# Feed-forward stage of a hybrid encoder step: each output product runs one input unit later, and the weight splits change their place in the queues

## The chip, the cores and the metric

The kernel runs on one core of a Trainium2 chip. The metric is the device time of one execution in microseconds (us), here a median of 3 runs. A core has engines that run side by side: TensorE (PE in the profile; its weight loads are PEld), VectorE (DVE), ScalarE (ACT), GpSimd (POOL) and SyncE (SP, which issues the loads here). Each engine takes its own instructions in the order written; engines wait for one another by semaphores.

## The reference

One layer of an encoder: three branches (a matrix memory, a causal convolution, cross-attention) on a normalised input, merged by gates, then a feed-forward block. Only the last part matters here:

```python
fa, fb = jnp.split(rms_norm(x, g_ffn_pre) @ w_ffn_in, 2, axis=-1)
x = x + rms_norm((jax.nn.silu(fa) * fb) @ w_ffn_out, g_ffn_post)
```

There are 1152 tokens (1024 of a prompt, 8 x 16 of later chunks), 1024 channels, and a hidden width of 2816. Everything is float32.

## The kernel before

**Products in three passes.** Float32 operands are split into a high part (a copy rounded to the fast float32 format, tiles with `_hi`) and a low part (what the rounding dropped, `_lo`). A product is three matmuls: high by high, high by low, low by high. A weight tile `w_raw` (128 x 1024, 512 KB) is loaded by SP (`load_job`), its high part is cast by ACT (`hi_job`, line 1876), its low part is subtracted by POOL (`lo_job`, line 1881). Each of these is called a job, and they have numbers in one sequence. There are four `w_raw` slots, and job n is loaded as soon as job n - 4 has its low part.

**Input units.** The hidden width is 22 tiles of 128. Tile m needs two input units: unit u = 2m gives `fa` of the tile in the PSUM banks 0 to 2, unit u = 2m + 1 gives `fb` in the banks 3 to 5. A unit (`in_unit`, line 1949) is 72 matmuls of 384 columns and begins with a wait for the low part of its own weight (`w_lo_done`, line 1950). The split weights of input units have two slots (`w_hi`, `w_lo`, slot u % 2), so that unit u + 1 can be split as soon as unit u - 1 is done.

**The gate.** After an even unit ACT reads its banks into `vb` (`evac`, line 2043, a tanh), DVE multiplies (line 2162). After the odd unit DVE multiplies again (line 2166), ACT casts `G_hi` (`g_hi`, line 2049) and POOL subtracts `G_lo` (`g_lo`, line 2105). There is one `vb`: the next `evac` waits for `G_lo`.

**Output products.** The 22 hidden tiles form six chunks of 3, 3, 4, 4, 4, 4 tiles (`CH`, with first tiles `BASE` = 0, 3, 6, 10, 14, 18). When a chunk is complete, `out_part` (line 1971) multiplies it by the matching rows of the output weight (`fo_hi`, `fo_lo`, the ROW jobs) for nine token tiles t, in banks 6 and 7 for even t and 3 and 4 for odd t. DVE adds each result into `Y_tok` (`collect`, line 2169). For t = 0 and 1 the last hidden tile of the chunk is kept back to the end of a first round over the others (lines 2008 to 2011). `out_after(u)` (line 1883) names the chunk that follows unit u. The ROW jobs of a chunk and its `G_hi` wait until all nine tiles of the chunk ahead are done (`fo_done`).

**The order in ACT's and POOL's queues** is written out by hand in the loops over u at lines 2077 and 2114. The jobs stand in the sequence IN(0), IN(1), ROW(0), IN(2), IN(3), ROW(1), and so on: IN(u) is the weight of input unit u, ROW(m) the output rows of hidden tile m.

Of the kernel before, what the change touches and what calls it, by code (L numbers as in the profile page):

```python
# [27 lines left out]
KT = D // P  # L28
# [11 lines left out]
FT = DFF // P  # L40
# [45 lines left out]
def hybrid_step(nc, a, o):  # L86
    ctx = ExitStack()
    with ctx:
# [506 lines left out]
        def thirds(t):  # L595
            return t.rearrange("p (c n) -> p c n", c=3)
# [1178 lines left out]
        U_F = U_BR + 3 * KT  # L1775
        CH, BASE = (3, 3, 4, 4, 4, 4), (0, 3, 6, 10, 14, 18)
        NC = len(CH)
        IN, ROW = 0, 1
        JOBS = []
        IN_JOB, ROW_JOB = {}, {}  # L1780
# [35 lines left out]
        def slot(t):  # L1816
            return Y[:, :, P * t:P * (t + 1)]

        def by_k(v):
            return v.rearrange("p (k c) -> p k c", k=KT)  # L1820

        def wo_banks(t):
            return 6 if t % 2 == 0 else 0
# [7 lines left out]
        def pair_by_k(b):  # L1831
            return PS[:, b:b + 2].rearrange("p n (k c) -> p (n k) c", k=4)
# [18 lines left out]
        def chunk_of(m):  # L1851
            return max(c for c in range(NC) if BASE[c] <= m)

        def job_raw(n):
            v = w_raw[:, n % RAW]
            return v if n >= U_F + KT and JOBS[n - U_F - KT][0] == IN else v.rearrange("p k c -> p (k c)")

        def job_parts(n):
            if n < U_F + KT:
                return wo_hi[:, n - U_F], wo_lo[:, n - U_F]  # L1860
            kind, m = JOBS[n - U_F - KT]
            if kind == IN:
                return w_hi[:, m % 2], w_lo[:, m % 2]
            return fo_hi[:, m - BASE[chunk_of(m)]], fo_lo[:, m - BASE[chunk_of(m)]]

        def hi_job(act, n):
            act.wait_ge(w_loaded[n % RAW], 16 * (n // RAW + 1))
            if n >= U_F + KT:
                kind, m = JOBS[n - U_F - KT]
                if kind == IN:  # L1870
                    act.wait_ge(w_used, U_F + m - 1)
                else:
                    act.wait_ge(wo_done, NT)
                    if chunk_of(m):
                        act.wait_ge(fo_done, NT * chunk_of(m))
            nc.scalar.copy(job_parts(n)[0], job_raw(n)).then_inc(w_hi_done, 1)  # L1876

        def lo_job(pool, n):
            pool.wait_ge(w_hi_done, n + 1)
            h_, l_ = job_parts(n)  # L1880
            nc.gpsimd.tensor_tensor(l_, job_raw(n), h_.bitcast(F32), ALU.subtract).then_inc(w_lo_done, 1)  # L1881

        def out_after(u):

            for c in range(NC):
                if u == (2 * BASE[c + 1] - 1 if c + 1 < NC else 2 * FT - 1):
                    return c
            return None

# [32 lines left out]
        def pe_ffn(pe):  # L1922
# [80 lines left out]
            for u in range(2, 2 * FT):  # L2003
                in_unit(u, (0, 1, 2), True)
                c = out_after(u)
                if c is not None:
                    last_k = CH[c] - 1
                    for t in range(2):
                        out_part(c, t, range(last_k))
                    for t in range(2):  # L2010
                        out_part(c, t, range(last_k, CH[c]))
                    for t in range(2, NT):
                        out_part(c, t, range(CH[c]))

        def act_ffn(act):
            def mix_his(t, h):
                act.wait_ge(part_done, 2 * KT + 4 * h + 4)
                if t > 1:
                    act.wait_ge(wo_done, t - 1)
                nc.scalar.copy(mix_hi[:, t % 2, 4 * h:4 * h + 4], Y[:, 4 * h:4 * h + 4, P * t:P * (t + 1)]).then_inc(m_hi, 1)  # L2020

            def square_y(t):
                act.wait_ge(wo_done, t + 1)
                nc.scalar.activation(slot(t), pair_by_k(wo_banks(t)), ACT.Square, accum_out=ss_y[:, t:t + 1]).then_inc(n_sy, 1)

            def square_x(t):
                act.wait_ge(n_xa, t + 1)
                nc.scalar.activation(slot(t), by_k(xb[:]), ACT.Square, accum_out=ss_x[:, t:t + 1]).then_inc(n_sx, 1)

            def scale_x(t):  # L2030
                act.wait_ge(n_px, t + 1)
                act.wait_ge(n_sx, t + 1)
                nc.scalar.activation(slot(t), by_k(xb[:]), ACT.Copy, scale=r_x[:, t:t + 1]).then_inc(n_xs, 1)

            def x_hi(t):
                act.wait_ge(n_gn, t + 1)
                nc.scalar.copy(A_hi[:, :, P * t:P * (t + 1)], slot(t)).then_inc(n_hi, 1)

            def evac(u):
                act.wait_ge(w_used, U_F + u + 1)  # L2040
                if u:
                    act.wait_ge(f_lo, u // 2)
                nc.scalar.activation(thirds(vb[:]), PS[:, 0:3, 0:TC], ACT.Tanh, scale=0.5).then_inc(f_th, 1)  # L2043

            def g_hi(m):
                act.wait_ge(f_g, m + 1)
                if chunk_of(m):
                    act.wait_ge(fo_done, NT * chunk_of(m))
                nc.scalar.copy(G_hi[:, m - BASE[chunk_of(m)]], vb[:]).then_inc(f_hi, 1)

            def y_square(t):
                act.wait_ge(y_acc, NT * (NC - 1) + t + 1)
                if t > 1:
                    act.wait_ge(y_sq, t - 1)
                else:
                    act.wait_ge(w_used, U_F + 2 * FT)
                nc.scalar.activation(y_junk[:, t % 2], Y_tok[:, t], ACT.Square, accum_out=ss_f[:, t:t + 1]).then_inc(y_sq, 1)

            for k in range(4):
                hi_job(act, U_F + k)  # L2060
            mix_his(0, 0)
            for k in range(4, KT):
                hi_job(act, U_F + k)
            mix_his(0, 1)
            hi_job(act, IN_JOB[0])
            hi_job(act, IN_JOB[1])
            for t in range(NT):
                if t + 1 < NT:
                    mix_his(t + 1, 0)
                    mix_his(t + 1, 1)  # L2070
                square_y(t)
                if t:
                    x_hi(t - 1)
                square_x(t)
                scale_x(t)
            x_hi(NT - 1)
            for u in range(2 * FT):
                if 0 < u < 2 * FT - 1:
                    hi_job(act, IN_JOB[u + 1])
                if u % 2 == 0:  # L2080
                    if u:
                        g_hi(u // 2 - 1)
                    evac(u)
                    hi_job(act, ROW_JOB[u // 2])
            g_hi(FT - 1)
            for t in range(NT):
                y_square(t)

        def pool_ffn(pool):
            def power_y(t):  # L2090
                pool.wait_ge(n_vy, t + 1)
                nc.gpsimd.tensor_tensor(r_y[:, t:t + 1], v_y[:, t:t + 1], minus_half[:, 0:1], ALU.pow).then_inc(n_py, 1)

            def power_x(t):
                pool.wait_ge(n_vx, t + 1)
                nc.gpsimd.tensor_tensor(r_x[:, t:t + 1], v_x[:, t:t + 1], minus_half[:, 0:1], ALU.pow).then_inc(n_px, 1)

            def y_power(t):
                pool.wait_ge(y_var, t + 1)
                nc.gpsimd.tensor_tensor(r_f[:, t:t + 1], v_f[:, t:t + 1], minus_half[:, 0:1], ALU.pow).then_inc(y_pow, 1)  # L2100

            def g_lo(m):
                pool.wait_ge(f_hi, m + 1)
                j = m - BASE[chunk_of(m)]
                nc.gpsimd.tensor_tensor(G_lo[:, j], vb[:], G_hi[:, j].bitcast(F32), ALU.subtract).then_inc(f_lo, 1)  # L2105

            for k in range(KT):
                lo_job(pool, U_F + k)
            lo_job(pool, IN_JOB[0])
            lo_job(pool, IN_JOB[1])  # L2110
            for t in range(NT):
                power_y(t)
                power_x(t)
            for u in range(2 * FT):
                if 0 < u < 2 * FT - 1:
                    lo_job(pool, IN_JOB[u + 1])
                if u % 2 == 0:
                    if u:
                        g_lo(u // 2 - 1)
                    lo_job(pool, ROW_JOB[u // 2])  # L2120
            g_lo(FT - 1)
            for t in range(NT):
                y_power(t)
# [208 lines left out]
```

## Time and profile before

| | us |
|---|---|
| median of 3 runs (lowest, highest) | 2810.96 (2810.66, 2811.33) |
| the profiled execution's own time | 2810.96 |
| its span (first to last instruction) | 2809.2 |
| TensorE matmul busy | 2687.1 (96%) |
| ScalarE busy | 624.5 (22%) |
| GpSimd busy | 651.1 (23%) |
| VectorE busy | 1088.2 (39%) |
| mean granted clock of TensorE | 0.987 of full speed |

Durations come from the one profiled execution, and sums are made against its span. The time of that execution is 1.8 us above the span. PEclk in the rows is the clock granted to TensorE as a share of full speed; 0.50 is the lower of the two levels. Matmul rows overlap one another in the pipeline, so the distance from start to start tells what one costs. An instruction's row ends with what kept its engine idle ahead of it, in brackets, if there was something.

### The profile page before, as it was taken

To read this page: it belongs to the slowest core of one execution; us is meant where nothing else is said; L and a number is where in the kernel's file an instruction comes from. 1 tells how busy PE (TensorE), PEld (TensorE's weight loads), DVE (VectorE), ACT (ScalarE), POOL (GpSimd) and SP (SyncE) were. 2 spreads that over 40 slices of the span, in tenths; PEclk is the share of its full clock that TensorE was granted. 3 is DMA by queue.
4 is the path that set the end of the run, shared out by engine and by line. 5 is a ranking of instruction groups with operands and counts; after the bars stand their busy time and mean duration, and the time that the engine had idled before them with its cause. 6 is when DMAs were issued, how large, how long until landed. Compare 5 with 4: busy or idle time off the path is not lost.

```text
span 2809.2 us, 37457 instructions
## 1 busy us (share of the span) xinstructions
PE 2687.1 (96%) x15080; PEld 2566.6 (91%) x15080; DVE 1088.2 (39%) x1334; ACT 624.5 (22%) x912; POOL 651.1 (23%) x332
## 2 busy tenths in 40 slices
PE   5899999999999999899998898999999999999998
PEld 5799999999999999898888887988989999989897
DVE  3320199999962222216643342345121111110115
ACT  3331111111113233205421141034211110201021
POOL 5421212222211221221201120140313231404131
PEclk9999999999999999999999999999999999999999
DMA  6422333334252223244474533442202020202013
GB/s 180 144 89 87 108 126 121 113 105 147 88 184 80 96 81 103 98 159 112 129 217 170 175 143 135 163 143 88 72 23 68 29 63 23 67 17 68 9 45 135
DMA packets 286828, 294.96 MB, mean 105 GB/s; under 512 B 11386, under 2 KB 250322, under 8 KB 286704
## 3 DMA queue, kind: packets, MB, share of 16 engines
q1 hardware_dynamic: 271800, 239.91, 27.5%
q10 hardware_dynamic: 14912, 53.48, 4.8%
q8 instruction: 75, 1.23, 0.2%
q14 instruction: 41, 0.34, 0.0%
HBM read 208.27 MB, written 85.55 MB: 105 GB/s over the span
## 4 chain that ended last, share of the span: by engine, by line
PE 49%; issue 38%; POOL 8%; DVE 2%; ACT 1%; DMA 1%; SPq 0%; POOLq 0%; DVEq 0%; ACTq 0%
PE PS L1966 19%; PE PS L261 11%; PE PS L1989 9%; POOL w_lo L253 7%; PE PS L1936 3%; PE PS L1531 1%; PE PS L1550 1%; PE PS L1206 1%; PE PS L1214 1%; PE PS L1172 1%; DVE x_T L536 0%; PE PS L1179 0%; DVE y_T L1369 0%; DMA stage<-in_state_conv 0%; PE PS L1167 0%
## 5 line engine op out<-in xcount | busy, mean ns | idle before, releaser
L261 PE MATMUL PS<-A_hi,w_hi 128*128 128x384 f32 x2496 | 574.0, 336 | 17.7 <-DVE A_lo L935 10.0
L261 PE MATMUL PS<-A_lo,w_hi 128*128 128x384 f32 x2496 | 571.7, 335 | 0.0
L261 PE MATMUL PS<-A_hi,w_lo 128*128 128x384 f32 x2496 | 571.0, 335 | 0.0
L253 POOL TENSOR_TENSOR w_lo<-w_raw,w_hi 128x1024 fp32r<-128x1024 f32 x120 | 306.8, 2559 | 1053.0 <-ACT w_hi L249 1053.0
L261 PEld LDWEIGHTS PS<-A_hi,w_hi 128*128 128x128 f32 x2496 | 446.7, 189 | 20.7 <-issue 17.3
L261 PEld LDWEIGHTS PS<-A_lo,w_hi 128*128 128x128 f32 x2496 | 447.1, 189 | 0.0
L261 PEld LDWEIGHTS PS<-A_hi,w_lo 128*128 128x128 f32 x2496 | 446.6, 188 | 0.0
L890 DVE SCALAR_TENSOR_TENSOR c_out<-ext,taps,c_out 128x1024 f32<-128x1024 f32 x480 | 424.0, 962 | 0.7 <-DVE c_out L890 0.7
L249 ACT CAST w_hi<-w_raw 128x1024 fp32r<-128x1024 f32 x120 | 126.4, 1053 | 1080.5 <-PE PS L261 1074.0
L1966 PE MATMUL PS<-A_hi,w_hi 128*128 128x384 f32 x1056 | 242.4, 334 | 2.8 <-POOL w_lo L1881 2.8
L1966 PE MATMUL PS<-A_lo,w_hi 128*128 128x384 f32 x1056 | 242.2, 334 | 0.0
L1966 PE MATMUL PS<-A_hi,w_lo 128*128 128x384 f32 x1056 | 242.1, 334 | 0.0
L1966 PEld LDWEIGHTS PS<-A_hi,w_hi 128*128 128x128 f32 x1056 | 188.1, 188 | 3.5 <-POOL w_lo L1881 3.1
L1966 PEld LDWEIGHTS PS<-A_lo,w_hi 128*128 128x128 f32 x1056 | 188.3, 188 | 0.0
L1966 PEld LDWEIGHTS PS<-A_hi,w_lo 128*128 128x128 f32 x1056 | 188.3, 188 | 0.0
L1881 POOL TENSOR_TENSOR fo_lo<-w_raw,fo_hi 128x1024 fp32r<-128x1024 f32 x22 | 52.9, 2405 | 420.0 <-ACT fo_hi L1876 420.0
L1881 POOL TENSOR_TENSOR w_lo<-w_raw,w_hi 128x1024 fp32r<-128x1024 f32 x44 | 106.3, 2419 | 146.4 <-ACT w_hi L1876 146.4
L2162 DVE SCALAR_TENSOR_TENSOR vb<-vb,PS 128x1152 f32<-128x1152 f32 x22 | 29.8, 1355 | 273.6 <-ACT vb L2043 273.6
L1989 PE MATMUL PS<-fo_hi,G_hi 128*128 128x512 f32 x396 | 123.0, 392 | 1.6 <-POOL G_lo L2105 1.6
L2043 ACT ACTIVATE vb<-PS 128x1152 f32<-128x1152 f32 x22 | 25.0, 1135 | 445.9 <-PE PS L1966 445.9
L1989 PE MATMUL PS<-fo_lo,G_hi 128*128 128x512 f32 x396 | 122.1, 389 | 0.0
L1989 PE MATMUL PS<-fo_hi,G_lo 128*128 128x512 f32 x396 | 122.0, 389 | 0.0
(289 smaller groups left out, 2795.6 us busy)
## 6 DMA issues: line engine op xcount, KB each, us to landing
proj_d<-stage ACTq DMA_DIRECT2D x80, 576.0 KB, 2.7
w_raw<-in_w_in SPq DMA_DIRECT2D x80, 512.0 KB, 4.2
w_raw<-in_w_ffn_in SPq DMA_DIRECT2D x44, 512.0 KB, 3.9
w_raw<-in_w_branch SPq DMA_DIRECT2D x24, 512.0 KB, 4.2
w_raw<-in_w_ffn_out SPq DMA_DIRECT2D x22, 512.0 KB, 3.5
glu<-proj_d SPq DMA_DIRECT2D x16, 576.0 KB, 5.9
gate_in<-proj_d SPq DMA_DIRECT2D x16, 576.0 KB, 6.3
part_d<-part_out SPq DMA_DIRECT2D x16, 576.0 KB, 4.7
```

The lines of the kernel that those rows point to most:

```text
L249: nc.scalar.copy(w_hi[:, s % SPLIT, 0:kt], w_raw[:, s, 0:kt]).then_inc(w_hi_done, 1)
L253: nc.gpsimd.tensor_tensor(w_lo[:, s % SPLIT, 0:kt], w_raw[:, s, 0:kt], w_hi[:, s % SPLIT, 0:kt].bitcast(F32), ALU.subtract).then_inc(w_lo_ ...
L261: last = nc.tensor.matmul(out, w[:, k], m(k, c), start=start and k == 0 and n == 0, stop=stop and k == kt - 1 and n == 2)
L890: steps.mark(nc.vector.scalar_tensor_tensor(out=c, in0=src, scalar=tap_scalar(w, k), in1=c, op0=ALU.mult, op1=ALU.add))
L1172: last = nc.tensor.matmul(PS[:, 0, P * h:P * (h + 1)], k_in[:, b, 2 * h + z], q_in[:, b, 2 * h + z], start=z == 0, stop=z == 1)
L1206: last = nc.tensor.matmul(PS[:, 4 + h, 0:E1], q_in[:, b, 2 * h + z], C_T[:, h, z], start=z == 0, stop=z == 1)
L1214: nc.tensor.matmul(PS[:, 2 * h + z, 0:E1], kw[:, h, P * z:P * (z + 1)], v1[:, h], start=True, stop=True).then_inc(ml_upd, 1)
L1881: nc.gpsimd.tensor_tensor(l_, job_raw(n), h_.bitcast(F32), ALU.subtract).then_inc(w_lo_done, 1)
L1936: last = nc.tensor.matmul(PS[:, b + z], m_, w_[:, k, 512 * z:512 * (z + 1)], start=k == 0 and n == 0, stop=k == KT - 1 and n == 2)
L1966: last = nc.tensor.matmul(PS[:, 3 * (u % 2) + c, 0:TC], w_[:, u % 2, k], m_[:, k, TC * c:TC * (c + 1)], start=k == 0 and n == 0, stop=k == ...
L1989: last = nc.tensor.matmul(PS[:, b + z], g_[:, k, P * t:P * (t + 1)], w_[:, k, 512 * z:512 * (z + 1)], start=k == 0 and n == 0, stop=k == C ...
L2162: nc.vector.scalar_tensor_tensor(out=thirds(vb[:]), in0=thirds(vb[:]), scalar=1.0, in1=PS[:, 0:3, 0:TC], op0=ALU.add, op1=ALU.mult).then_i ...
```

## The change

The output product of a chunk other than the last now follows the first input unit of the next chunk, and not the last unit of its own; DVE's `collect` moves with it, as both ask `out_after`. In the queues of ACT and POOL, turn u of the loop now splits the jobs from IN(u) up to the one ahead of IN(u + 1), where it split IN(u + 1) at its start and, in even turns, ROW(u / 2) after `evac`. IN(0) and IN(1) are split ahead of the loop as they were.

```diff
+        def jobs_for(u):
+
+            return [n for n in range(IN_JOB[u], IN_JOB[u + 1] if u + 1 < 2 * FT else U_F + KT + len(JOBS))]
+
         def out_after(u):

             for c in range(NC):
-                if u == (2 * BASE[c + 1] - 1 if c + 1 < NC else 2 * FT - 1):
+                if u == (2 * BASE[c + 1] if c + 1 < NC else 2 * FT - 1):
                     return c
             return None
@@ act_ffn
             for u in range(2 * FT):
-                if 0 < u < 2 * FT - 1:
-                    hi_job(act, IN_JOB[u + 1])
+                if u:
+                    for n in jobs_for(u):
+                        if n > IN_JOB[1]:
+                            hi_job(act, n)
                 if u % 2 == 0:
                     if u:
                         g_hi(u // 2 - 1)
                     evac(u)
-                    hi_job(act, ROW_JOB[u // 2])
             g_hi(FT - 1)
@@ pool_ffn
             for u in range(2 * FT):
-                if 0 < u < 2 * FT - 1:
-                    lo_job(pool, IN_JOB[u + 1])
-                if u % 2 == 0:
-                    if u:
-                        g_lo(u // 2 - 1)
-                    lo_job(pool, ROW_JOB[u // 2])
+                if u:
+                    for n in jobs_for(u):
+                        if n > IN_JOB[1]:
+                            lo_job(pool, n)
+                if u and u % 2 == 0:
+                    g_lo(u // 2 - 1)
             g_lo(FT - 1)
```

ACT's queue in the kernel before, from the evacuation of unit 2 (the first row) to past that of unit 4. `w_hi` is the cast of an input unit's weight, `fo_hi` that of a ROW job, `vb<-PS` the evacuation; x2 stands for two in a row:

```order
L2043 ACTIVATE vb<-PS 128x1152
L1876 CAST fo_hi<-w_raw 128x1024
L1876 CAST w_hi<-w_raw 128x1024 x2
L2049 CAST G_hi<-vb 128x1152
L2043 ACTIVATE vb<-PS 128x1152
L1876 CAST fo_hi<-w_raw 128x1024
L1876 CAST w_hi<-w_raw 128x1024 x2
```

The same stretch in the changed kernel, where the evacuation has line 2047 and the cast of `G_hi` line 2053:

```order
L2047 ACTIVATE vb<-PS 128x1152
L1876 CAST w_hi<-w_raw 128x1024
L1876 CAST fo_hi<-w_raw 128x1024
L1876 CAST w_hi<-w_raw 128x1024
L2053 CAST G_hi<-vb 128x1152
L2047 ACTIVATE vb<-PS 128x1152
L1876 CAST w_hi<-w_raw 128x1024
```

Behind the evacuation of unit 2 the two casts of the kernel before are those of units 4 and 5. In the changed kernel the first is that of unit 3 and the second that of unit 4: the cast for an odd unit now stands behind the evacuation of the even unit ahead of it.

DVE's queue before, from the gate of unit 4 (its two multiplications at lines 2162 and 2166) over the nine collects of chunk 0:

```order
L2162 SCALAR_TENSOR_TENSOR vb<-vb,PS 128x1152
L2166 SCALAR_TENSOR_TENSOR vb<-vb,PS 128x1152
L2175 COPY Y_tok<-PS 128x1024 x9
L2162 SCALAR_TENSOR_TENSOR vb<-vb,PS 128x1152
L2166 SCALAR_TENSOR_TENSOR vb<-vb,PS 128x1152
```

And in the changed kernel (lines 2167, 2171 and 2180):

```order
L2167 SCALAR_TENSOR_TENSOR vb<-vb,PS 128x1152
L2171 SCALAR_TENSOR_TENSOR vb<-vb,PS 128x1152
L2167 SCALAR_TENSOR_TENSOR vb<-vb,PS 128x1152
L2180 COPY Y_tok<-PS 128x1024 x9
L2171 SCALAR_TENSOR_TENSOR vb<-vb,PS 128x1152
```

The collects now stand between the two multiplications of the next hidden tile, and the output product on TensorE stands between its two input units.

## Rows read from the trace of the kernel before

**Rows 1.** The page: busy time by engine.
```profile
PE 2687.1 (96%) x15080; PEld 2566.6 (91%) x15080; DVE 1088.2 (39%) x1334; ACT 624.5 (22%) x912; POOL 651.1 (23%) x332
```

**Rows 2.** The chain that ended last, 1990 to 2809 us: by line; two pieces.
```profile
by line: PE PS L1966 64.6%; PE PS L1989 31.2%; issue 1.1%; POOL w_lo L1881 0.9%; POOL G_lo L2105 0.6%; DVE Y_tok L2184 0.3%; POOL fo_lo L1881 0.3%; ACT w_hi L1876 0.3%; DVE Y_tok L2188 0.2%; ACT fo_hi L1876 0.1%; POOLq L88 0.1%; POOL r_f L2
...
2302.56 49.26 PE PS L1989 x216
...
2650.05 99.86 PE PS L1966 x576
```

**Rows 3.** Waits of TensorE, 1970 to 2809 us: total, times, longest.
```profile
PE PS L1966 <- POOL w_lo L1881: 2.8, 1, 2.8
PE PS L1989 <- POOL G_lo L2105: 1.6, 2, 0.8
```

**Rows 4.** Timeline around the end of unit 2: start, us, engine, line, tiles.
```profile
2013.91 0.68 PE L1966 MATMUL PS<-A_hi,w_hi 128*128 128x384 f32 x3
2014.11 1.14 ACT L2043 ACTIVATE vb<-PS 128x1152 f32<-128x1152 f32 x1 [12.99 <-PE PS L1966]
...
2015.14 1.04 ACT L1876 CAST fo_hi<-w_raw 128x1024 fp32r<-128x1024 f32 x1
...
2015.35 1.35 DVE L2162 SCALAR_TENSOR_TENSOR vb<-vb,PS 128x1152 f32<-128x1152 f32 x1 [15.42 <-ACT vb L2043]
...
2016.08 1.05 ACT L1876 CAST w_hi<-w_raw 128x1024 fp32r<-128x1024 f32 x1
2016.26 2.41 POOL L1881 TENSOR_TENSOR fo_lo<-w_raw,fo_hi 128x1024 fp32r<-128x1024 f32 x1 [10.00 <-ACT fo_hi L1876]
...
2026.64 1.06 ACT L1876 CAST w_hi<-w_raw 128x1024 fp32r<-128x1024 f32 x1 [9.52 <-PE PS L1966]
...
2027.78 2.40 POOL L1881 TENSOR_TENSOR w_lo<-w_raw,w_hi 128x1024 fp32r<-128x1024 f32 x1 [6.75 <-ACT w_hi L1876]
```

**Rows 5.** Timeline at the wait ahead of unit 2.
```profile
1998.20 0.34 PE L1966 MATMUL PS<-A_hi,w_lo 128*128 128x384 f32 x1
...
1998.90 4.72 POOL L1881 TENSOR_TENSOR w_lo<-w_raw,w_hi 128x1024 fp32r<-128x1024 f32 x2
...
2001.32 0.79 PE L1966 MATMUL PS<-A_hi,w_hi 128*128 128x384 f32 x3 [2.78 <-POOL w_lo L1881]
```

**Rows 6.** Timeline in the output product of chunk 0, and its end.
```profile
2056.38 0.61 PE L1989 MATMUL PS<-fo_hi,G_lo 128*128 128x512 f32 x2
...
2057.81 0.73 PE L1989 MATMUL PS<-fo_hi,G_hi 128*128 128x512 f32 x2 [0.82 <-POOL G_lo L2105]
...
2085.60 1.23 DVE L2175 COPY Y_tok<-PS 128x1024 f32<-128x1024 f32 x1 [2.85 <-PE PS L1989]
...
2089.48 0.69 PE L1966 MATMUL PS<-A_hi,w_hi 128*128 128x384 f32 x3
```

**Rows 7.** Timeline: matmuls behind gaps of TensorE, and at speed again.
```profile
1255.72 0.30 PE L1217 MATMUL PS<-ident,y_T 32*128 32x32 f32 x2 [4.30 <-SPq L271]
...
1759.61 1.32 PE L261 MATMUL PS<-A_hi,w_hi 128*128 128x384 f32 x3 [4.33 <-POOL A_lo L1690]
...
1765.18 0.70 PE L261 MATMUL PS<-A_hi,w_hi 128*128 128x384 f32 x3
...
1876.57 0.72 PE L1936 MATMUL PS<-wo_hi,mix_hi 128*128 128x512 f32 x2 [3.57 <-DVE Y_lo L2128]
...
1881.01 0.63 PE L1936 MATMUL PS<-wo_hi,mix_hi 128*128 128x512 f32 x2
```

**Rows 8.** Stretches: length, busy by engine, PEclk, DMA share, GB/s.
```profile
1256.10:1263.00 6.90, 6.53 (x29) 6.30 (x30) 0.97 (x3) 0.00 (x0) 3.49 (x2) 0.51 0.01 2
...
1757.90:1764.80 6.90, 5.19 (x16) 5.20 (x17) 0.00 (x0) 0.00 (x0) 1.34 (x2) 0.51 0.62 220
...
1877.60:1881.00 3.40, 3.40 (x9) 2.63 (x9) 2.73 (x3) 0.00 (x0) 1.71 (x2) 0.53 0.80 238
...
2001.30:2005.00 3.70, 3.68 (x21) 3.68 (x22) 0.00 (x0) 0.00 (x0) 3.70 (x2) 1.00 0.83 235
```

**Rows 9.** The page: loads of input weights, count, KB, us to landing.
```profile
w_raw<-in_w_ffn_in SPq DMA_DIRECT2D x44, 512.0 KB, 3.9
```

## The prediction, made before the changed kernel was run

> **What bounds the kernel now.** I read the page's busy times first, then the chain for the stage that the change touches, then TensorE's waits there, and last the timeline around one unit. TensorE is busy for 96% of the span while ScalarE and GpSimd are at 22% and 23% [rows 1], so only what makes TensorE wait can cost much, and only TensorE's own waits can be won. In the feed-forward stage the chain is the input matmuls (line 1966, 64.6%) and the output matmuls (line 1989, 31.2%); all the splitting together is about 2% of it [rows 2]. Late in the stage one piece of 99.86 us holds the 576 matmuls of eight units without a break, so a unit takes 12.48 us, or 0.173 us a matmul; the output product of a chunk of four is 49.26 us for 216 matmuls, or 0.228 each [rows 2]. In the whole stage TensorE waits once for a split weight (2.8 us) and twice for `G_lo` (1.6 us together) [rows 3]. That is all there is to gain.
>
> **What the later output product removes.** The two waits for `G_lo` belong to the chunks of three tiles (0 and 1), whose first round is too short for the gate. In chunk 0 two matmuls start at 2056.38 and the next at 2057.81 [rows 6]. At the spacing of 0.228 us it would have been 2056.84, so the wait costs 0.97 us of starts, and the first matmuls behind a gap come 0.11 us slower (0.79 us for three against 0.68) [rows 4, 5]. One unit later `G_lo` is long there: twice 1.08 is 2.2 us gained. The chunks of four show no such wait. The moved product adds no wait of its own. Unit 7 now follows the product at once and needs the collect of tile 7, which ran at 2085.60 for 1.23 us, while the matmuls behind tile 8 started at 2089.48 [rows 6]: 2.6 us of cover. DVE's first collect now stands behind the first multiplication of the next gate, which ends 2.8 us behind the start of what follows the unit (2016.70 against 2013.91) [rows 4], ahead of the first tile's end at 30 matmuls of 0.228, or 6.8 us.
>
> **What the new place of the splits costs.** The split of an odd unit's weight was ahead of the evacuation: ACT cast it as soon as the unit two back had freed the slot, a whole unit (12.48 us) before use. Now the cast of IN(3) stands behind the evacuation of unit 2, which waits for all of unit 2. When unit 2 ends, TensorE has nothing: unit 3 begins with the wait for its low part. From the start that unit 3's first matmul had, 2013.91, the path is [rows 4]: to the evacuation's start 0.20 us (2014.11); to the start of the cast behind it 1.03 (2015.14); from a `w_hi` cast to POOL's subtraction 1.14 (2026.64 to 2027.78); from the start of a subtraction to the first matmul that waited for it 2.42 (1998.90 to 2001.32) [rows 5]. The sum is 4.79 us of later start. `G_hi` and the ROW job are not in this path: they stand behind it. POOL is free by then, its work for the unit before took some 5 us of 12.48.
>
> How many units pay it? Even units do not: IN(4) is cast right behind ROW(1) early in unit 3, with 12 us to go. Odd units behind an output product do not: evacuation, cast and subtraction (4.79 us) lie beside at least 162 matmuls of 0.228, or 37 us. These are units 7, 13, 21, 29 and 37. Unit 1 is split ahead of the loop. Left are 3, 5, 9, 11, 15, 17, 19, 23, 25, 27, 31, 33, 35, 39, 41 and 43: sixteen, and 16 x 4.79 = 76.6 us. The wait ahead of unit 2 stays, since the casts of ROW(0) and IN(2) and their subtractions keep their order. The end stays too: ROW(21) and the gate of unit 43 have the first round of the last chunk above them as before.
>
> What else is queued behind the late cast: ROW(m), IN(u + 1) and then `G_hi`. At a chunk's start ROW(m) waits for the end of the output product and IN(8) behind it, but it is then needed only after unit 7, in 12.48 us, against 2.2 us of casts and 4.8 of subtractions. The loads do not bind: SP's order is unchanged, an odd unit's load waits for the low part of the even job of the tile before, two units earlier, and lands 3.9 us behind its issue [rows 9].
>
> **A term that the instructions do not show: TensorE's clock.** A stall of 4.79 us between starts is about 4.6 us of idle engine. The trace has gaps of that size, and behind them the granted clock is at its lower level, 1.2 GHz. Behind the gap of 4.33 us the first 18 matmuls of 384 columns took 5.57 us (1759.61 to 1765.18) [rows 7] where 18 x 0.173 is 3.12: 2.45 us lost, with PEclk at 0.51 for 6.9 us [rows 8]. Behind the gap of 3.57 us, 12 matmuls of 512 columns took 4.44 us against 12 x 0.228, or 2.74: 1.7 us lost [rows 7], with 3.4 us at 0.53 [rows 8]. Behind a gap of 4.30 us the low clock lasted 6.9 us with TensorE busy for 6.53 [rows 7, 8]; for long matmuls that would be up to 3.3 us. Behind the gap of 2.78 us the clock stayed at 1.00 [rows 5, 8], and only the 0.11 us of the restart was paid. So a stall's second price lies between 0.1 and 3.3 us. I take 2.1, midway between the two rows with dense matmuls behind them, of which the nearer in length gives 2.45: the length of the low stretch plainly varies from gap to gap, and there are 16 to average over. 16 x 2.1 = 33.6 us.
>
> The Trainium skill, "TensorE: Matmul & The Clock Gate", section "What's actually happening", puts the penalty of the slow start at under 1% of a typical kernel's span. By that the term would stay below 28 us, and the sum would be below 2913 us.
>
> GpSimd's subtraction will start while DVE runs the gate's multiplication. In the trace that pair already ran together: POOL started at 2016.26, in the middle of DVE's 2015.35 to 2016.70, and took its usual 2.41 us [rows 4]. So nothing is added. The Trainium skill, "SBUF — State Buffer", section "SBUF: two separate sides", tells of a port pair that these two engines lock for a whole instruction; if that caught this pair, POOL would start at the end of the multiplication, 0.4 us later in each stall, and the sum would be 6.7 us higher.
>
> **The sum.** 2809.2 (span) + 76.6 + 33.6 - 2.2 = 2917.2 us, and with the 1.8 us by which the profiled execution's time is above its span, 2919 us. That execution has the median's time, 2810.96, so the change is +108 us, or 3.8%.
>
> **Rivals.**
> - The stalls come but the clock mostly holds or comes back faster than behind the two dense rows. For it speaks the gap of 2.78 us; against it that both dense gaps over 3.5 us paid. With 0.1 us a stall: 2809.2 + 76.6 + 1.8 - 2.2 + 1.8 = 2887 us; up to 2907 counts as this case.
> - The stalls cost more: the low clock lasts as behind the gap of 4.30 us (16 x (4.79 + 3.3) - 2.2 gives 2938 us), or the odd units behind an output product pay too (21 x 6.9 - 2.2 gives 2954 us). For the second speaks only that ACT then waits on `fo_done`; against it that this wait stands behind the cast which unit 7 needs.
> - Not slower: the one mechanism is that the split still gets done beside the even unit, so that nothing but the two `G_lo` waits changes, and the time is 2811 - 2 = 2809 us. It needs ACT to cast IN(u) before the evacuation of unit u - 1 is through. The order of the queue has it behind, and the rows show no ACT instruction out of its order. A single stall of 6.9 us would already outweigh the gain of 2.2.
> - The change doesn't do what it says: of the six products five move, and three of these (the chunks of four among the first five) had no wait to lose, so the gain is 2.2 us and not five times 1.1. This is in the sum.
>
> **Chances.** My forecast, sixteen stalls with the clock falling behind most of them (2907 to 2931 us): 0.79. Stalls at little clock cost (2885 to 2907): 0.10. More costly (2931 to 2960): 0.07. Not slower: 0.04. A difference under 0.2% (5.6 us) could not be told from none. From these: slower 0.96, the same 0.03, faster 0.01. The range of 2887 to 2938 us goes by the two bounds of the clock's price, 0.1 and 3.3 us in each of 16 stalls (2938 from 16 x (4.79 + 3.3) - 2.2).
>
> **What would show it.** In the profile of the changed kernel TensorE's wait for `w_lo` at the input matmuls should be 17 times, of 2.8 us once and about 4.6 us sixteen times, some 77 us in all, and the two waits for `G_lo` in the middle of the stage gone. In each stall ACT should show evacuation, then `w_hi` cast, then POOL its subtraction, with the matmul at its end. PEclk should be near 0.5 for 3 to 7 us behind most of the stalls and 1.00 elsewhere. ROW and even units should show no wait. If there are fewer stalls, or the odd units behind the products have one, the reading of the queues was wrong; if the stalls are right and the time is under 2907 or over 2931, the clock term was.

## The result and the profile after

| | before | changed |
|---|---|---|
| median, us (lowest to highest) | 2811.14 (2810.66 to 2811.91), 4 runs | 2919.20 (2918.54 to 2922.66), 4 runs |
| profiled span, us | 2809.2 | 2915.6 |
| mean granted clock | 0.987 | 0.971 |

The ratio is 1.0386, with a 95% interval of 1.0369 to 1.0405: 108 us slower. The forecast was 2919 us. The profiled execution of the changed kernel took 2917.35 us, a little less than the median, so the two spans differ by 106.4 us.

The page of the changed kernel has these busy times, against [rows 1]:

```profile
PE 2719.5 (93%) x15080; PEld 2594.4 (89%) x15080; DVE 1087.9 (37%) x1334; ACT 622.3 (21%) x912; POOL 653.4 (22%) x332
```

The instructions are the same in number. TensorE's busy time is 32 us longer, though it runs the same matmuls, and its share is lower. These are two losses: it works more slowly for a while, and it stands idle.

TensorE's waits in the feed-forward stage (total us, times, longest), against [rows 3]:

```profile
PE PS L1970 <- POOL w_lo L1881: 76.2, 17, 4.6
```

Seventeen waits for a split weight, where there was one. The two for `G_lo` are gone.

The timeline at the end of unit 2 (start, us, engine, line, tiles, in brackets the idle time ahead), against [rows 4]:

```profile
2013.34 0.34 PE L1970 MATMUL PS<-A_hi,w_lo 128*128 128x384 f32 x1
2013.72 1.13 ACT L2047 ACTIVATE vb<-PS 128x1152 f32<-128x1152 f32 x1 [13.01 <-PE PS L1970]
2014.74 1.04 ACT L1876 CAST w_hi<-w_raw 128x1024 fp32r<-128x1024 f32 x1
2014.95 1.35 DVE L2167 SCALAR_TENSOR_TENSOR vb<-vb,PS 128x1152 f32<-128x1152 f32 x1 [15.43 <-ACT vb L2047]
...
2015.86 2.36 POOL L1881 TENSOR_TENSOR w_lo<-w_raw,w_hi 128x1024 fp32r<-128x1024 f32 x1 [12.38 <-ACT w_hi L1876]
...
2018.27 0.69 PE L1970 MATMUL PS<-A_hi,w_hi 128*128 128x384 f32 x1 [4.59 <-POOL w_lo L1881]
```

Read from top to bottom it is one chain: the last matmul of unit 2, the evacuation, the cast of IN(3) that stands behind it in ACT's queue, POOL's subtraction, the first matmul of unit 3. POOL had been idle for 12.38 us; it did not wait because it was busy, it waited because the cast came late. That first matmul took 0.69 us where one takes 0.33. The granted clock says why (the stretch of 3.5 us behind this stall, in the columns of [rows 8]):

```profile
2018.20:2021.70 3.50, 3.43 (x11) 3.43 (x12) 0.00 (x0) 0.00 (x0) 3.50 (x3) 0.50 0.45 152
```

It is at its lower level, and 11 matmuls ran in this stretch, where 20 run in one of the same length at full clock (a row of that kind stands below the table of idle times).

The chain that ended last, in time (start, us, what), over two stalls and the first output product, against [rows 2]:

```profile
2018.27 27.53 PE PS L1970 x144
...
2046.85 1.04 ACT w_hi L1876
2047.89 0.07 issue
2047.96 2.37 POOL w_lo L1881
2050.33 0.04 issue
2050.38 26.82 PE PS L1970 x144
2077.20 37.06 PE PS L1993 x162
2114.25 0.88 PE PS L1970 x5
```

The stretches of 144 matmuls are two units each, 24.96 us at full clock from start to start; such a piece, with the slower first matmuls and the end of the last one, takes 25.25 us at full clock (shown below). Here they take 27.53 and 26.82. Behind the output product (162 matmuls, 37.06 us) unit 7 follows without a piece of ACT or POOL between.

The clock over the stage, up to the last chunk's product (stretch and its length; busy us and count of PE, PEld, DVE, ACT, POOL; granted clock; DMA share; GB/s). First the kernel before, then the changed one:

```profile
2001.00:2749.00 748.00, 746.04 (x3992) 705.56 (x3993) 110.52 (x86) 106.95 (x103) 203.71 (x84) 1.00 0.14 43
```

```profile
2001.00:2856.00 855.00, 781.58 (x3995) 736.73 (x3996) 110.52 (x86) 105.88 (x103) 201.53 (x83) 0.95 0.12 37
```

**Where the 108 us are.** From the start of the first input matmul (1972.4 before, 1972.0 after) to that of the last output matmul (2798.8 and 2905.2, the last start of line 1989 or 1993) the stage took 826.3 us before and 933.2 after: 106.8 us more, so the loss lies in this stage alone. Sixteen idle times of 4.59 us, with the 0.16 us that a matmul in the pipeline reaches over the next one's start, give 16 x 4.75 = 76.0 us. The slower matmuls behind them are read from start to start: from one stall's end at 2018.27 to the next one's at 2050.38 are 32.11 us, less 24.96 of two units and 4.75 of the stall, which leaves 2.40. Over the sixteen stalls this remainder is between 1.4 and 2.9 us, 33.0 us together; 0.11 to 0.14 us of each is the restart, which is paid at full clock too. The later product gave 2.2 us back (below). 76.0 + 33.0 - 2.2 = 106.8.

### The profile page after: what moved, and what is told of

Read it like the earlier page. It is cut to its first block, busy times and chain, and to the rows that moved or that the text cites. A ratio compares the mean times of both kernels' runs of the same rounds, so it can differ in the third digit from the quotient of the medians.

```text
span 2915.6 us, 37457 instructions
## 1 busy us (share of the span) xinstructions
PE 2719.5 (93%) x15080; PEld 2594.4 (89%) x15080; DVE 1087.9 (37%) x1334; ACT 622.3 (21%) x912; POOL 653.4 (22%) x332
## 3 DMA queue, kind: packets, MB, share of 16 engines
q1 hardware_dynamic: 271800, 239.91, 26.7%
## 4 chain that ended last, share of the span: by engine, by line
PE 48%; issue 38%; POOL 9%; DVE 2%; ACT 1%; DMA 1%; POOLq 0%; SPq 0%; ACTq 0%; DVEq 0%
PE PS L1970 20%; PE PS L261 11%; PE PS L1993 9%; POOL w_lo L253 7%; PE PS L1940 3%; POOL w_lo L1881 1%; PE PS L1531 1%; PE PS L1550 1%; PE PS L1206 1%; PE PS L1214 1%; ACT w_hi L1876 1%; PE PS L1172 1%; DVE x_T L536 0%; PE PS L1179 0%; DVE y_T L1369 0%
## 5 line engine op out<-in xcount | busy, mean ns | idle before, releaser
L261 PE MATMUL PS<-A_hi,w_hi 128*128 128x384 f32 x2496 | 574.1, 336 | 17.5 <-DVE A_lo L935 10.0
L261 PE MATMUL PS<-A_lo,w_hi 128*128 128x384 f32 x2496 | 571.2, 335 | 0.0
L261 PE MATMUL PS<-A_hi,w_lo 128*128 128x384 f32 x2496 | 570.6, 335 | 0.0
L261 PEld LDWEIGHTS PS<-A_hi,w_hi 128*128 128x128 f32 x2496 | 446.9, 189 | 20.6 <-issue 17.0
L261 PEld LDWEIGHTS PS<-A_lo,w_hi 128*128 128x128 f32 x2496 | 446.8, 189 | 0.0
L261 PEld LDWEIGHTS PS<-A_hi,w_lo 128*128 128x128 f32 x2496 | 446.5, 188 | 0.0
L1970 PE MATMUL PS<-A_hi,w_hi 128*128 128x384 f32 x1056 | 257.8, 351 | 76.2 <-POOL w_lo L1881 76.2
L1970 PEld LDWEIGHTS PS<-A_hi,w_hi 128*128 128x128 f32 x1056 | 198.6, 199 | 82.0 <-POOL w_lo L1881 81.6
L1970 PE MATMUL PS<-A_lo,w_hi 128*128 128x384 f32 x1056 | 253.4, 346 | 0.0
L1970 PE MATMUL PS<-A_hi,w_lo 128*128 128x384 f32 x1056 | 251.6, 344 | 0.0
L1970 PEld LDWEIGHTS PS<-A_lo,w_hi 128*128 128x128 f32 x1056 | 198.9, 197 | 0.0
L1970 PEld LDWEIGHTS PS<-A_hi,w_lo 128*128 128x128 f32 x1056 | 197.5, 196 | 0.0
L2171 DVE SCALAR_TENSOR_TENSOR vb<-vb,PS 128x1152 f32<-128x1152 f32 x22 | 29.8, 1354 | 325.3 <-PE PS L1970 325.3
L2167 DVE SCALAR_TENSOR_TENSOR vb<-vb,PS 128x1152 f32<-128x1152 f32 x22 | 29.8, 1354 | 272.8 <-ACT vb L2047 272.8
L2110 POOL TENSOR_TENSOR G_lo<-vb,G_hi 128x1152 fp32r<-128x1152 f32 x22 | 58.7, 2667 | 252.3 <-ACT G_hi L2053 252.3
```

Source lines behind the costliest of these rows:

```text
L261: last = nc.tensor.matmul(out, w[:, k], m(k, c), start=start and k == 0 and n == 0, stop=stop and k == kt - 1 and n == 2)
L1970: last = nc.tensor.matmul(PS[:, 3 * (u % 2) + c, 0:TC], w_[:, u % 2, k], m_[:, k, TC * c:TC * (c + 1)], start=k == 0 and n == 0, stop=k == ...
L2167: nc.vector.scalar_tensor_tensor(out=thirds(vb[:]), in0=thirds(vb[:]), scalar=1.0, in1=PS[:, 0:3, 0:TC], op0=ALU.add, op1=ALU.mult).then_i ...
L2171: nc.vector.scalar_tensor_tensor(out=thirds(vb[:]), in0=thirds(vb[:]), scalar=0.5, in1=PS[:, 3:6, 0:TC], op0=ALU.mult, op1=ALU.mult).then_ ...
```

## The experiments

The theory was the prediction's: the cast of an odd unit's weight behind the evacuation costs sixteen stalls, each with a second price in clock, and the product's place is worth the two `G_lo` waits. The rivals were that the product's new place costs, that both parts are needed, that POOL's order matters, and that the slow matmuls have another cause than idleness. Each kernel was compared with runs of the kernel before on the same chip, whose medians in the three sets were 2812.6, 2811.8 and 2811.9 us.

### One part of the change at a time

The product alone: the kernel before with

```diff
-                if u == (2 * BASE[c + 1] - 1 if c + 1 < NC else 2 * FT - 1):
+                if u == (2 * BASE[c + 1] if c + 1 < NC else 2 * FT - 1):
```

> The kernel before with one part of the change: the output product and the collects one input unit later, the split queues as they were. Theory (the queues cost everything, the product's place is worth the two G_lo waits): 2811.1 - 2.2 = 2808.9 us, no wait of TensorE for w_lo but the one of 2.8 us, no wait for G_lo in chunks 0 and 1. Rival (the later product costs a good part of the 108 us, by its banks or by DVE's collects between the two multiplications of a gate): clearly slower, by tens of us, with waits for Y_tok or vb in TensorE's list.

Measured: 2809.57 us against 2812.61, ratio 0.9988 (0.9979 to 0.9997). From first input matmul to last output matmul the stage took 824.2 us, 2.2 less than before. TensorE's waits in it:

```profile
PE PS L1966 <- POOL w_lo L1881: 2.8, 1, 2.8
```

The two waits for `G_lo` are gone and nothing came in their place. This part of the change is a small gain, as large as the sum had it.

The queues alone: the changed kernel with that line taken back.

```diff
-                if u == (2 * BASE[c + 1] if c + 1 < NC else 2 * FT - 1):
+                if u == (2 * BASE[c + 1] - 1 if c + 1 < NC else 2 * FT - 1):
```

> The kernel before with the other part of the change: the split queues as in the changed kernel, the output product where it was. Theory: now no odd unit follows a product, so all 21 of the units 3 to 43 pay the price that the changed kernel's trace shows, 4.75 us of later start and 2.1 of slow clock: 2811.1 + 21 x 6.87 = 2955 us, with 22 waits for w_lo (one of 2.8 us, 21 of 4.6). Rival (both parts are needed for the loss): no more than the changed kernel's 2919 us.

Measured: 2955.56 us, ratio 1.0509 (1.0493 to 1.0525), where 2955 was expected.

```profile
PE PS L1970 <- POOL w_lo L1881: 99.1, 22, 4.6
```

Twenty-two waits: the one ahead of unit 2 and all 21 odd units from 3 on. So the queues carry the whole loss, and the product in its later place hides five of the stalls. The two parts are tied together in this way only: the split order is bad by itself, and less so with the product moved. The stage was 143.6 us longer than before, 6.84 for each stall.

### Which queue

The changed kernel with one job put back to its old place, in ACT's loop only:

```diff
                 if u:
                     for n in jobs_for(u):
-                        if n > IN_JOB[1]:
+                        if n > IN_JOB[1] and (u % 2 == 0 or n != IN_JOB[u]):
                             hi_job(act, n)
                 if u % 2 == 0:
                     if u:
+                        hi_job(act, IN_JOB[u + 1])
                         g_hi(u // 2 - 1)
                     evac(u)
```

> The changed kernel with one thing put back, in ACT's queue only: the cast of an odd unit's weight stands ahead of the evacuation of the even unit before it. POOL's queue, the ROW jobs and the product stay as changed. Theory (the cast behind the evacuation is the whole cause): all sixteen stalls go, 2809 us as with the product moved alone. Rival (POOL's order matters too, its subtraction now stands behind the one for G_lo): part of the stalls stay, between 2809 and 2919 us.

Measured: 2809.44 us, ratio 0.9989 (0.9980 to 0.9998), the time of the product moved alone.

```profile
PE PS L1970 <- POOL w_lo L1881: 2.8, 1, 2.8
```

With this cast moved, ACT's queue has the order of the kernel before again. POOL's queue was left as changed, with the subtraction of an odd unit's weight behind that of `G_lo`, and that costs nothing. The cause is one instruction in every second turn: a cast that stands behind a wait for the end of the unit ahead.

The reverse, ACT's queue as changed and POOL's as before, cannot be run, as the code shows. POOL would subtract the weight of IN(3) ahead of `G_lo` of tile 0, the evacuation of unit 2 waits for that `G_lo`, and the cast of IN(3) stands behind that evacuation: each would wait for the next for ever. So POOL's new order is what ACT's new order needs, and not a second cause.

### What the second price of a stall is

The changed kernel with matmuls of no use ahead of each odd unit that does not follow a product. They write to bank 6, which belongs to the output products and holds nothing at these places (the waits in `fill` see to that), so TensorE works while it waits:

```diff
+            def fill(u, n):
+                pe.wait_ge(n_gn, NT)
+                pe.wait_ge(n_st, NT)
+                done = sum(1 for c in range(NC - 1) if 2 * BASE[c + 1] < u)
+                if done:
+                    pe.wait_ge(y_acc, NT * done)
+                for i in range(n):
+                    nc.tensor.matmul(PS[:, 6], A_hi[:, 0, 0:P], A_hi[:, 0, 0:512], start=True, stop=True)
+
             for u in range(2, 2 * FT):
+                if u % 2 and out_after(u - 1) is None:
+                    fill(u, 20)
                 in_unit(u, (0, 1, 2), True)
```

> The changed kernel with 20 matmuls of 512 columns that compute nothing of use, ahead of each of the sixteen odd units that stall, into a free bank: 20 x 0.228 = 4.56 us, just inside the stall. The waits for the weight are unchanged. Theory (the second part of each stall's price, 2.1 us, is the granted clock after an idle engine): TensorE is never idle for long, the clock stays at 1.00, and 34 us come back: 2885 to 2888 us. Rival (the matmuls behind a stall are slow because ACT, POOL and the loads run beside them): they stay slow, 2919 us or more.

Measured: 2890.64 us, ratio 1.0273 (1.0257 to 1.0289). That is 78.0 us above the kernel before of its own set, where the changed kernel is 108.1 us above its own: 30.0 us less. The timeline at the end of unit 2, with unit 3's first matmuls in the last row:

```profile
2017.01 4.74 PE L1960 MATMUL PS<-A_hi 128*128 128x512 f32 x20
2017.21 1.14 ACT L2058 ACTIVATE vb<-PS 128x1152 f32<-128x1152 f32 x1 [12.97 <-PE PS L1979]
...
2021.81 0.79 PE L1979 MATMUL PS<-A_hi,w_hi 128*128 128x384 f32 x3
```

And the clock over the stage:

```profile
2001.00:2856.00 855.00, 851.15 (x4437) 787.55 (x4436) 125.66 (x102) 112.97 (x113) 211.31 (x90) 1.00 0.14 44
```

The weight comes as late as before, 4.80 us behind the start that unit 3 could have had, while ACT, POOL and the loads do the same work beside it. But the clock is 1.00 and the matmuls run at full speed. So the second price is what idleness does to the clock, and not contention. From the first input matmul to the last output matmul the stage is 902.7 us, 30.5 less than in the changed kernel. The time lies 3 to 6 us above the expected 2885 to 2888. In the profiled execution (2891.43 us) 3.5 us of that arose ahead of the stage: its first input matmul started at 1975.5, against 1972.0.

The same with 10 matmuls instead of 20:

```diff
-                    fill(u, 20)
+                    fill(u, 10)
```

> As the run with 20 matmuls ahead of each stalling unit, but with 10: 2.3 us of them, so that TensorE then sits idle for about 2.3 us before the weight is there. Theory (a short gap of idleness costs nothing but itself, as the one of 2.8 us in the kernel before): clock at 1.00 and the same time as with 20, 2886 to 2891 us. Rival (any gap of a few us behind an evacuation lowers the clock): 2905 to 2920 us.

Measured: 2901.44 us, ratio 1.0316 (1.0300 to 1.0331). It is above what the theory expected and below the rival's range. The chain over four stalls (the piece of POOL ahead of each is left out):

```profile
2265.54 25.25 PE PS L1979 x144
...
2295.36 26.81 PE PS L1979 x144
...
2326.75 25.25 PE PS L1979 x144
...
2430.82 26.82 PE PS L1979 x144
```

Each stretch is two units behind an idle time of 2.28 or 2.29 us. Behind some stalls it takes 25.25 us, behind others 26.7 to 26.8, and nothing lies between. Two rows tell why, the first behind the stall at 2020.58, the second behind that at 2172.14:

```profile
2020.50:2024.00 3.50, 3.42 (x20) 3.42 (x20) 0.00 (x0) 0.00 (x0) 3.50 (x3) 1.00 0.47 156
```

```profile
2172.10:2175.60 3.50, 3.46 (x12) 3.46 (x13) 0.00 (x0) 0.00 (x0) 3.50 (x2) 0.57 0.45 158
```

The same idle time, the same work, and once the clock stayed at its upper level while the other time it fell to the lower one. Nine of the sixteen stalls show it.

Two more lengths, with 15 and with 5 matmuls (`fill(u, 15)` and `fill(u, 5)`). The expectations say 8 of 16 for the run with 10; counted over all stretches it is nine:

> As with 10 and 20 matmuls ahead of each stalling unit, with 15: 3.4 us of them, 1.1 us idle. With 10, an idle time of 2.28 us, the stretch behind 8 of 16 stalls was 1.57 us longer (low clock), behind the other 8 not; with 20 none was. Theory (the shorter the idle time, the more rarely the clock falls): at 1.1 us it falls in none, 2886 to 2891 us. Rival (whatever is idle can lower it, with a share that does not depend on the length): some 8 of 16 again, about 2901 us.

> The same with 5 matmuls: 1.1 us of them, 3.4 us idle. Theory (the longer the idle time, the more often and the longer the low clock): all or nearly all of 16 stalls show it, at 1.6 us or more each, so 2911 to 2919 us. Rival (a fixed share): 8 of 16, about 2901 us.

Measured: 2888.99 us with 15 (2 runs, ratio 1.0274, 1.0245 to 1.0304) and 2914.72 us with 5 (2 runs, 1.0366, 1.0336 to 1.0396). Both lie in the range of the theory that the share grows with the idle time, and not at the 2901 us of a fixed share. With 15 every stretch of two units behind a stall took 25.23 to 25.27 us. With 5, fifteen of the sixteen were longer; the clean one and its neighbours:

```profile
2670.30 27.97 PE PS L1979 x144
...
2777.09 25.25 PE PS L1979 x144
2806.91 27.95 PE PS L1979 x144
```

### A stall made shorter

The changed kernel with the input units' loops turned round, so that the low part of the weight is needed only in the last third of a unit:

```diff
-                pe.wait_ge(w_lo_done, IN_JOB[u] + 1)
+                pe.wait_ge(w_hi_done, IN_JOB[u] + 1)
...
-                for k in range(KT):
-                    for n, (w_, m_) in enumerate(((w_hi, A_hi), (w_hi, A_lo), (w_lo, A_hi))):
+                for n, (w_, m_) in enumerate(((w_hi, A_hi), (w_hi, A_lo), (w_lo, A_hi))):
+                    if n == 2:
+                        pe.wait_ge(w_lo_done, IN_JOB[u] + 1)
+                    for k in range(KT):
```

> The changed kernel with each input unit's matmuls in another order: both passes with the high part of the weight over all eight k (48 matmuls, 8.3 us), then the pass with the low part, and the wait for the low part only there. Theory: a stall now ends with the cast and not with POOL's subtraction, 0.2 + 1.03 + 1.05 + 0.1, or 2.4 us of later start, idle 2.2 us, and at that length the clock stays at 1.00. So a stall costs 2.5 us and not 6.87: 2919 - 16 x 4.4 - 2.8 (unit 2's own wait) = 2846 us. If the clock fell all the same: about 2876 us. Rival (the subtraction stays the limit, as it is then late for the third pass): no gain.

Measured: 2850.41 us, ratio 1.0138 (1.0123 to 1.0154), 69 us less than the changed kernel. TensorE's waits:

```profile
PE PS L1972 <- ACT w_hi L1876: 34.5, 16, 2.2
```

The releaser is ACT now and no longer POOL, sixteen times 2.15 us. The wait ahead of unit 2 is gone. Thirteen of the sixteen stalls kept the full clock and three did not, at about 1.6 us each: together some 4.7 us, which is about what the time lies above the expectation (4.4 us), since that had all sixteen at full clock.

The idle times and what followed, each from one profiled execution, all in the same stage and ahead of the same sixteen units:

| idle ahead of the odd unit, us | stalls with the low clock behind them |
|---|---|
| 1.2 (15 matmuls) | 0 of 16 |
| 2.15 (high passes first) | 3 of 16 |
| 2.28 (10 matmuls) | 9 of 16 |
| 3.4 (5 matmuls) | 15 of 16 |
| 4.59 (the changed kernel) | 16 of 16 |

One place does not fit this series. The wait ahead of unit 2 [rows 5] stands in nine of the traces, the one of before among them, with 2.76 to 2.79 us of idle time, and behind it the clock was at 1.00 in all nine. In the changed kernel:

```profile
2000.90:2004.40 3.50, 3.50 (x20) 3.50 (x21) 0.00 (x0) 0.00 (x0) 2.58 (x1) 1.00 0.73 218
```

So the length of the idle time alone does not decide: 0 of 9 here, and 9 of 16 at 2.28 us elsewhere. What else does was not tried.

### Versions that are faster than both

The wait ahead of unit 2 [rows 5] is the last one for a split weight. Two ways to remove it were tried, both with the product moved. One puts the weight of the next even unit ahead of the ROW job in the sequence of jobs; ACT's loop, and POOL's alike:

```diff
-                for n in range(2):
-                    IN_JOB[2 * (BASE[c] + j) + n] = U_F + KT + len(JOBS)
-                    JOBS.append((IN, 2 * (BASE[c] + j) + n))
-                ROW_JOB[BASE[c] + j] = U_F + KT + len(JOBS)
-                JOBS.append((ROW, BASE[c] + j))
+                m = BASE[c] + j
+                for u in ((0, 1, 2) if m == 0 else (2 * m + 1, 2 * m + 2)):
+                    if u < 2 * FT:
+                        IN_JOB[u] = U_F + KT + len(JOBS)
+                        JOBS.append((IN, u))
+                ROW_JOB[m] = U_F + KT + len(JOBS)
+                JOBS.append((ROW, m))
...
-                if 0 < u < 2 * FT - 1:
-                    hi_job(act, IN_JOB[u + 1])
                 if u % 2 == 0:
                     if u:
+                        hi_job(act, IN_JOB[u + 1])
                         g_hi(u // 2 - 1)
                     evac(u)
+                    if u + 2 < 2 * FT:
+                        hi_job(act, IN_JOB[u + 2])
                     hi_job(act, ROW_JOB[u // 2])
```

> The kernel before with the product one unit later, and in the split queues the weight of the next even unit ahead of the ROW job, loads in the same order. Theory: the wait ahead of unit 2 was for POOL, which subtracted ROW(0) for 2.39 us first; it falls from 2.8 to 0.4 us. 2.4 us less than with the product moved alone, 0.1% : a ratio to the kernel before of 0.998. Rival (the cast or the load of that weight is late as well): the wait stays over 1 us.

Measured: 2807.03 us against 2811.76, ratio 0.9982 (0.9973 to 0.9991).

```profile
PE PS L1968 <- POOL w_lo L1883: 0.5, 1, 0.5
```

The other is the kernel before with the product moved (the one line of the first experiment) and the loops turned round as above:

```diff
-                pe.wait_ge(w_lo_done, IN_JOB[u] + 1)
+                pe.wait_ge(w_hi_done, IN_JOB[u] + 1)
...
+                    if n == 2:
+                        pe.wait_ge(w_lo_done, IN_JOB[u] + 1)
```

> The kernel before with the product one unit later and the input units' matmuls in the order of high passes first. Theory: the last wait of the stage for a split weight, 2.8 us ahead of unit 2, is covered by 48 matmuls and goes altogether; no other wait comes: 2.9 us less than with the product moved alone, a ratio to the kernel before of 0.998. Rival (the new order of passes costs something in each unit, since neighbouring matmuls change their weights otherwise): slower by a fraction of a us in each of 44 units.

Measured: 2807.01 us, ratio 0.9980 (0.9971 to 0.9989). TensorE's list of waits in the stage is empty, and from 2001 to 2743 us it is busy without a break:

```profile
2001.00:2743.00 742.00, 742.00 (x3974) 702.28 (x3974) 110.63 (x87) 108.56 (x103) 204.73 (x84) 1.00 0.14 43
```

Both are some 4.7 us faster than the kernel before. Against the version with the product alone they were not compared in the same set, and their intervals overlap with its own, so the further 2 us are shown by the waits and not by the time.

## Why the prediction was right, point by point

- **The sum**: it was made for the span, 2917.2 us, and the span came to 2915.6. The stage had 106.8 us more where 108.0 were forecast. That the median of 2919.20 meets the forecast of 2919 to 0.2 us is luck, as its runs lie between 2918.54 and 2922.66.
- **The later product's gain**, 2.2 us: the product alone shortened the stage by 2.2.
- **The path of a stall**, 4.79 us: measured 4.75. Evacuation to cast 1.02 (1.03 was taken), cast to subtraction 1.12 (1.14), subtraction to matmul 2.41 (2.42). The reading that gave it was the order of ACT's queue, and putting that one cast back removed all of it.
- **The number of stalls**, sixteen: sixteen, at the units named. That the units behind a product pay nothing because the product covers them is shown by the queues alone, where 21 paid. The prediction has an odd unit's load wait for a low part two units earlier; by the numbers of the jobs it is three (IN(4) for IN(7)). Nothing hung on it: no cast of a stall waited for its load.
- **The clock's price**, 2.1 us a stall: measured 33.0 / 16 = 2.06, between 1.4 and 2.9 in single stalls, the restart of 0.1 us counted in, as the prediction did. Here the value was a choice between two rows, so part of the agreement is luck; the mechanism is shown by the filled stalls. In the prediction the Trainium skill, "TensorE: Matmul & The Clock Gate", section "What's actually happening", stood for under 1% of a typical kernel's span. The 33.0 us are 1.1% of 2915.6, a little above, as this kernel pays the slow start sixteen times.
- **The clock's lower bound**, 0.1 us, taken from the gap of 2.78 us in the kernel before [rows 5, 8]: this step missed. One gap without a fall of the clock was read as if a gap of that length never lowered it. With idle times of 2.28 us nine of sixteen stalls paid some 1.6 us. More traces of the same gap would not have helped, as it kept the clock at 1.00 in all nine; it took gaps at other places. The sum did not hang on it, as its stalls are 4.59 us long, but the expectations of two experiments did.
- **POOL beside DVE**: POOL started at 2015.86, while DVE's multiplication ran from 2014.95 to 2016.30, and took 2.36 us. POOL did not wait for the multiplication's end, as the rows of before had it. The prediction names the Trainium skill, "SBUF — State Buffer", section "SBUF: two separate sides", and asks what a lock would cost: a start at 2016.30, 0.4 us later, which did not happen. That section ties the lock to a VectorE instruction in a two-port mode or with two inputs in SBUF. This multiplication reads one input from SBUF (`vb`) and one from PSUM, so the trace does not contradict it.
- **The rivals**: the stalls at full clock (2887 us) turned out to be what the filled stalls give, 2889 us, but not what the changed kernel does. Dearer stalls did not come: no single remainder was above 2.9 us, where the bound was 3.3. That the odd units behind a product pay too (2954 us) is the time of the queues alone, 2956 us, with another cause: there no product stands ahead of them. "Not slower" needed the cast ahead of the evacuation, and with it there the time was indeed 2809 us.

## What to carry to other kernels

In a queue that is worked off in order, an instruction inherits every wait ahead of it. Before moving a preparation (a cast, a split, a load), ask which wait it lands behind: if that is the end of the very work that it should run beside, its whole chain is exposed, here 4.75 us in each of sixteen places, while the two engines that do it are idle for four fifths of the time. A long piece of independent work placed between the two (the output product) hides such a chain, which is why it pays to count where each one falls.

A stall of TensorE can cost more than its idle time: here 2.06 us more on average at 4.59 us of it, 0.1 at 1.2. Read the granted clock behind the gaps of the trace and price both; and take gaps at more than one place before saying that a length is free.

## What was unexpected of the hardware

Whether the clock falls behind an idle time of a given length is not fixed. With 2.28 us it fell behind 9 of 16 stalls that were alike to 0.01 us, and each time it cost about the same, 1.5 to 1.6 us. The share rose with the idle time, from 0 of 16 at 1.2 us to 16 of 16 at 4.59 us, where single prices ranged from 1.4 to 2.9 us. Yet the longer gap of 2.76 to 2.79 us ahead of unit 2 kept the clock in nine traces of nine. What decides in a single case was not tried.

That work without a use can pay was shown as well: 20 superfluous matmuls in each of 16 stalls made the changed kernel some 30 us faster, though still slower than one without stalls.
